# A branch merge on TensorE: plain float32 products in place of three products of rounded part and rest

## The chip, the cores and the metric

The kernel runs on one NeuronCore of a Trainium2 chip. The metric is the device time of one execution in microseconds. Three runs of the kernel before took 1980.82, 1991.40 and 1997.72 us; their median is 1991.4 us. The profile is that of one execution with a span, from its first instruction to its last, of 1975.9 us.

## The reference, cut to what matters

One layer of a hybrid model is applied to 512 latent tokens and 128 context tokens, 640 in all. Three branches (A: RWKV, B: neighbourhood attention, C: S5) each give 512 values per token. The merge projects each branch to 1024, weighs it with a gate, and sums:

```python
def merge_branches(y_a, y_b, y_c, zg, p):
    y = jnp.stack([y_a, y_b, y_c], axis=2)
    gates = jax.nn.sigmoid(zg.astype(F32)).reshape(zg.shape[:2] + (3, D_MODEL))
    merged = jnp.sum(jnp.einsum('btnc,ncd->btnd', y, p['w_branch']) * gates, axis=2)
    return merged @ p['w_out']
```

The change touches the `einsum` with `w_branch`, and nothing else of the arithmetic. All inputs are float32. After the merge come a residual with layer norm, a router and a mixture of 64 experts.

## The kernel before, in words

The program is a row of phases with a barrier of all engines between them. The phase of interest is `merge_phase`; the recurrence (`rwkv_phase`) runs before it, the residual and the router (`residual_router_phase`) after it. Instructions are issued on each engine in the order in which the code has them; engines wait for one another by semaphores.

The merge has 24 tiles, three branches (order B, C, A) by eight blocks of 128 output channels. A tile is a product of a 512 x 128 weight block (four blocks k of 128 x 128) with the branch's 512 x 640 values. Its result stays channel-major, 128 x 640, in PSUM: two halves of 320 columns in two banks, double buffered by tile. VectorE multiplies it with the tile's gate (L2374, L2375), writes it for the first branch into `mT`, and adds it there for the other two (L2378).

Before the change each product is made as three (`mm3`, L2115). ScalarE writes the weights rounded to the chip's short float32 form (`w_hi`, L2296) and GpSimd the rest (`w_lo`, L2240); for the branch's values ScalarE writes `y_hi` and VectorE `y_lo` (L2311, L2360 for the first branch in quarters; L2307, L2343 for the others, three and two tiles ahead). TensorE then sums hi x hi, hi x lo and lo x hi, 24 products of 320 columns per tile. PE waits before a tile for `g_wlo`, before a branch for `g_ylo`, and for the gate product of two tiles before (`g_pr`).

Between the tiles 1 to 5 TensorE also does other work: `turned`, four transposes that bring branch A's 128 tokens to channel-major, and up to tile 3 `gated`, a plain float32 product of 512 columns. VectorE's `finish` (L2351 to L2357) prepares these tokens; GpSimd makes its bonus term (L2242).

Loads: SP's queue holds a ring of four weight blocks (256 KB) and four gate tiles (320 KB). The load for tile t is issued when tile t - 4 has been used. Every third tile SP also loads a 512 KB piece of the next phase's weights (`wo`). ScalarE's queue issues six rows of the modulation (512 KB each, L2327), one per tile from tile 8 on, and at the end the kernel's input again (2048 KB and 512 KB, L2332, L2333).

Of the kernel before, what the change touches and what calls it, by code (L numbers as in the profile page):

```python
# [8 lines left out]
F32 = mybir.dt.float32  # L9
F32R = mybir.dt.float32r  # L10
I32 = mybir.dt.int32
U32 = mybir.dt.uint32
ACT = mybir.ActivationFunctionType
# [4 lines left out]
P = 128  # L18
# [2095 lines left out]

def mm3(nc, out, w_hi, w_lo, x_hi, x_lo, first, last):  # L2115


    nc.tensor.matmul(out, w_hi, x_hi, start=first, stop=False)
    nc.tensor.matmul(out, w_hi, x_lo, start=False, stop=False)
    return nc.tensor.matmul(out, w_lo, x_hi, start=False, stop=last)  # L2120


MERGE_ORDER = [(n, f) for n in (1, 2, 0) for f in range(D // P)]


def merge_buffers(nc, m, a, early):
# [33 lines left out]
    y_in = part(m.mods, "p a c d -> p (a c d)", 0, 2 * MT * N).rearrange("p (b k n) -> p b k n", b=2, k=MT)  # L2160
    m.y_in = [y_in[:, 0], y_in[:, 1]]
    m.m_w = part(m.h2T, "p k n -> p (k n)", 0, 4 * MIX).rearrange("p (r k c) -> p r k c", r=4, k=MT)
# [3 lines left out]
    m.f_bv = part(m.acc, "p t d -> p (t d)", 0, NT * MIX).rearrange("p (t h v) -> p t h v", t=NT, h=HEADS)  # L2166
    m.f_ya = part(m.x1, "p t d -> p (t d)", F_YA, MT * N).rearrange("p (k n) -> p k n", k=MT)
    return sum(tail), sum(out)


F_SO, F_YA = 2184, 2056


def merge_first(nc, m, a, sp):

    w, gs, y_in = m.m_w, m.m_gs, m.y_in[0]

    w_br = a["w_branch"].rearrange("n (k p) d -> n p k d", p=P)
    for t, (n, f) in enumerate(MERGE_ORDER[:4]):
        sp.dma_start(w[:, t], w_br[n, :, :, f * P:(f + 1) * P]).then_inc(m.g_land_w[t], 16)  # L2180
        if t == 0:
            for k in range(MT):
                sp.dma_start(y_in[:, k], m.y_dram[n, :, k]).then_inc(m.g_quarter[k], 16)
        sp.dma_start(gs[:, t], m.g_dram[n * (D // P) + f]).then_inc(m.g_land_s[t], 16)


def merge_phase(nc, m, a):

    FT = D // P
    NH = N // 2  # L2190
    ORDER = MERGE_ORDER
    LAST = len(ORDER)
    mT, w, gs, pr, y_in = m.mT, m.m_w, m.m_gs, m.m_pr, m.y_in
    bv, so, ya = m.f_bv, m.f_so, m.f_ya
    g2, gg_, gb = m.g2w, m.gng, m.gnb
    with ExitStack() as c2:
        def sb2(name, shape, dt=F32):
            return c2.enter_context(nc.sbuf_tensor(name, shape, dt))

        y_hi, y_lo = sb2("mg_yh", [P, 2, MT, N], F32R), sb2("mg_yl", [P, 2, MT, N], F32R)  # L2200
        w_hi, w_lo = sb2("mg_wh", [P, 2, MT, P], F32R), sb2("mg_wl", [P, 2, MT, P], F32R)
        pb_0, pb_1 = (c2.enter_context(nc.psum_tensor(x, [P, 2, 512], F32)) for x in ("ps_b0", "ps_b1"))
        ps_g = c2.enter_context(nc.psum_tensor("ps_fg", [P, 2, 512], F32))
        ps_t = c2.enter_context(nc.psum_tensor("ps_ft", [P, 2, 512], F32))
        (m.g_y2, m.g_yhi, m.g_ylo, m.g_whi, m.g_wlo, m.g_b_mm, m.g_pr, m.g_sum, m.o_w, m.o_x, m.o_g) = sems(
            nc, m, "g_y2 g_yhi g_ylo g_whi g_wlo g_b_mm g_pr g_sum o_w o_x o_g")
        (m.f_g_mm, m.f_bvd, m.f_y, m.f_t_mm, m.f_t, m.f_s_mm, m.f_s, m.f_out, m.f_dve) = sems(
# [5 lines left out]
        with nc.Block() as block:  # L2213

            @block.sync
            def _(sp):
                for t, (n, f) in enumerate(ORDER):
                    if t >= 4:
                        sp.wait_ge(m.g_wlo, t - 3)
                        sp.wait_ge(m.g_pr, t - 3)  # L2220
                    if t == 3:
                        sp.dma_start(y_in[1], m.y_dram[ORDER[FT][0]]).then_inc(m.g_y2, 16)
                        sp.wait_ge(m.f_s, 2)
                        sp.dma_start(a["new_rwkv"].rearrange("d h v k -> v d h k"), so[0:HD]).then_inc(m.f_out, 16)
# [7 lines left out]
            @block.gpsimd  # L2232
            def _(pool):
                G = nc.gpsimd
                BONUS = {0: (0, 1), 1: (2, 3), 2: (4,)}
                for t in range(LAST):
                    pool.wait_ge(m.g_whi, t + 1)
                    if t >= 2:
                        pool.wait_ge(m.g_b_mm, t - 1)
                    G.tensor_tensor(w_lo[:, t % 2], w[:, t % 4], w_hi[:, t % 2].bitcast(F32), ALU.subtract).then_inc(m.g_wlo, 1)  # L2240
                    for i in BONUS.get(t, ()):
                        G.tensor_tensor(bv[:, i], m.vt[:, i].rearrange("p (h v) -> p h v", h=HEADS),  # L2242
                                        m.bon[:, i].unsqueeze(2).to_broadcast([P, HEADS, HD]), ALU.mult).then_inc(m.f_bvd, 1)

            @block.tensor
            def _(pe):
# [21 lines left out]
                for t in range(LAST):  # L2268
                    b, y = t % 2, t // FT % 2
                    pe.wait_ge(m.g_wlo, t + 1)  # L2270
                    if t and t % FT == 0:
                        pe.wait_ge(m.g_ylo, MT + t // FT)
                    if t >= 2:
                        pe.wait_ge(m.g_pr, t - 1)
                    for o, sl in ((pb_0[:, b, 0:NH], slice(0, NH)), (pb_1[:, b, 0:NH], slice(NH, N))):
                        for k in range(MT):
                            if t == 0:
                                pe.wait_ge(m.g_ylo, k + 1)
                            last = mm3(nc, o, w_hi[:, b, k, :], w_lo[:, b, k, :], y_hi[:, y, k, sl], y_lo[:, y, k, sl],
                                       k == 0, k == MT - 1)  # L2280
                    last.then_inc(m.g_b_mm, 1)
                    if 1 <= t <= NT:
                        turned(t - 1)
                        if t + 1 < NT:
                            gated(t + 1)

            @block.scalar
            def _(act):
                A = nc.scalar.activation

                def rounded(t):

                    act.wait_ge(land[t % 4], 16 * (t // 4 + 1))
                    if t >= 2:
                        act.wait_ge(m.g_b_mm, t - 1)
                    A(w_hi[:, t % 2], w[:, t % 4], ACT.Identity).then_inc(m.g_whi, 1)  # L2296

                def branch(b):

                    if b == 1:  # L2300
                        act.wait_ge(m.g_y2, 16)
                        src = y_in[1]
                    else:
                        act.wait_ge(m.f_t, NT)
                        act.wait_ge(m.g_b_mm, FT)
                        src = ya
                    A(y_hi[:, b % 2], src, ACT.Identity).then_inc(m.g_yhi, 1)  # L2307
                rounded(0)
                for k in range(MT):
                    act.wait_ge(y_quarter[k], 16)  # L2310
                    A(y_hi[:, 0, k], y_in[0][:, k], ACT.Identity).then_inc(m.g_yhi, 1)  # L2311
                for d in range(2):
# [3 lines left out]
                for t in range(LAST):  # L2316
                    if t + 1 < LAST:
                        rounded(t + 1)
                    if 1 <= t <= NT:
# [3 lines left out]
                    if FT <= t < FT + len(ROWS):  # L2323
                        row, which, c = ROWS[t - FT]
                        if t == FT:
                            act.wait_ge(m.g_ylo, MT + 1)
                        act.dma_start(row[:, c], m.mods_dram[c, which * D:(which + 1) * D].partition_broadcast(P)).then_inc(m.o_g, 16)  # L2327
                    if t % FT == FT - 3 and t // FT < 2:
                        branch(t // FT + 1)
                act.wait_ge(m.g_ylo, MT + 2)  # L2330
                act.wait_ge(m.f_bvd, NT)
# [4 lines left out]
            def _(dve):  # L2336
                V = nc.vector
                link = Chain(dve, m.f_dve)

                def branch(b):  # L2340

                    dve.wait_ge(m.g_yhi, MT + b)
                    V.tensor_tensor(y_lo[:, b % 2], y_in[1] if b == 1 else ya, y_hi[:, b % 2].bitcast(F32),  # L2343
                                    ALU.subtract).then_inc(m.g_ylo, 1)

                def finish(i):
# [10 lines left out]
                    V.tensor_tensor(y, y, ps_g[:, i % 2, :], ALU.mult).then_inc(m.f_y, 1)  # L2357
                for k in range(MT):
                    dve.wait_ge(m.g_yhi, k + 1)
                    V.tensor_tensor(y_lo[:, 0, k], y_in[0][:, k], y_hi[:, 0, k].bitcast(F32), ALU.subtract).then_inc(m.g_ylo, 1)  # L2360
                for t, (n, f) in enumerate(ORDER):
# [11 lines left out]
                    o = mT[:, f] if t < FT else pr[:, b]  # L2373
                    V.tensor_tensor(o[:, 0:NH], gs[:, t % 4, 0:NH], pb_0[:, b, 0:NH], ALU.mult)  # L2374
                    V.tensor_tensor(o[:, NH:N], gs[:, t % 4, NH:N], pb_1[:, b, 0:NH], ALU.mult).then_inc(m.g_pr, 1)  # L2375
                    if t >= FT:
                        dve.wait_ge(m.g_pr, t + 1)
                        V.tensor_tensor(mT[:, f], mT[:, f], pr[:, b], ALU.add).then_inc(m.g_sum, 1)  # L2378
                    if t % FT == FT - 2 and t // FT < 2:
                        branch(t // FT + 1)  # L2380

# [855 lines left out]
```

## Time and profile before

| what | value |
|---|---|
| median of three runs | 1991.4 us (1980.82 to 1997.72) |
| span of the profiled execution | 1975.9 us |
| median of the runs less that span | 15.5 us |
| TensorE busy | 1807.8 us, 91% of the span |
| merge: first product starts to last product's start | 1149.74 to 1247.17 us |

What the page gives of the profiled execution is its span; what a run takes in addition before the first instruction and after the last lies outside it, and the three runs are 4.9, 15.5 and 21.8 us above the span. In rows of a timeline the first number is the start, the second the duration. TensorE's instructions overlap: the time that one costs is the distance to the next one's start, not its duration. A plain float32 product of the program stands in the trace as two MATMUL records with two weight loads; a product of the short form is one record.

### The profile page before, as it was taken

What the parts mean: (1) busy time and instruction counts of PE and PEld (TensorE: products, weight loads), DVE (VectorE), ACT (ScalarE), POOL (GpSimd) and SP (SyncE); (2) the same over time, 40 slices, a digit from 0 to 9 for tenths busy, and PEclk for the clock granted to TensorE, in tenths of its full rate; (3) what the DMA queues carried; (4) which work ended last, traced back from release to release, by engine and by line L of the source; (5) the groups of instructions that cost most, each with busy time, mean ns of one, the idle gap of its engine ahead of it and who ended that gap; (6) DMA issues with size and microseconds to landing.
All of it is one profiled execution on the core that took longest, in us unless ns stands there. A gap on an engine that the chain in (4) does not pass through costs nothing. (4 is left out here: it accounts for less than half of the span.)

```text
span 1975.9 us, 44998 instructions
## 1 busy us (share of the span) xinstructions
PE 1807.8 (91%) x18164; PEld 1295.6 (66%) x18164; DVE 1007.3 (51%) x2092; ACT 492.0 (25%) x935; POOL 673.6 (34%) x1023
## 2 busy tenths in 40 slices
PE   7989999989888999999999879997699999999967
PEld 2555655455656777777777769555677888878833
DVE  3768865728633664555565566457522222222228
ACT  2111132130033443443443322012112122221200
POOL 5518100000004434443444353222444455444530
PEclk9999999989989999999999989998899999999978
DMA  9133556664222232223120167402789999999956
GB/s 306 54 121 104 188 202 232 209 242 150 92 85 87 71 92 69 76 74 76 52 63 16 35 220 254 146 33 84 257 317 328 320 304 327 343 344 327 355 229 270
DMA packets 228096, 353.30 MB, mean 179 GB/s; under 512 B 38273, under 2 KB 156820, under 8 KB 224484
## 3 DMA queue, kind: packets, MB, share of 16 engines
q1 hardware_dynamic: 201070, 298.11, 44.4%
q0 software_dynamic: 23840, 42.65, 6.2%
q10 hardware_dynamic: 3030, 10.28, 1.4%
q8 instruction: 120, 1.97, 0.4%
q14 instruction: 36, 0.29, 0.0%
HBM read 305.80 MB, written 83.03 MB: 197 GB/s over the span
## 5 line engine op out<-in xcount | busy, mean ns | idle before, releaser
L2956 DVE TENSOR_TENSOR me_hh<-me_sg,ps_ju 128x128 f32<-128x128 f32 x76 | 21.9, 288 | 370.7 <-PE ps_jd L2908 357.7
L460 PE MATMUL ps_s<-hT,w_in_sb 128*128 128x512 f32 x432 | 193.9, 602 | 0.0
L2900 PE MATMUL ps_jg<-me_xT,me_wg 128*128 128x128 f32 x1216 | 151.3, 278 | 1.9 <-DVE me_hh L2956 1.9
L2900 PE MATMUL ps_ju<-me_xT,me_wu 128*128 128x128 f32 x1216 | 148.3, 275 | 0.0
L2908 PE MATMUL ps_jd<-me_wd,me_hh 128*128 128x512 f32 x304 | 144.3, 597 | 2.4 <-DVE me_yb L2962 2.4
L2900 PEld LDWEIGHTS ps_jg<-me_xT,me_wg 128*128 128x128 f32 x1216 | 144.7, 195 | 2.3 <-issue 2.2
L460 PEld LDWEIGHTS ps_s<-hT,w_in_sb 128*128 128x128 f32 x432 | 81.3, 193 | 93.0 <-issue 92.2
L2900 PEld LDWEIGHTS ps_ju<-me_xT,me_wu 128*128 128x128 f32 x1216 | 142.1, 192 | 0.0
L1356 PE MATMUL ps_gs<-hT,gt_w 128*128 128x512 f32 x240 | 137.1, 654 | 3.2 <-PEq L84 3.2
L2929 ACT ACTIVATE me_xT<-ps_jx 128x1024 f32<-128x1024 f32 x77 | 79.0, 1026 | 208.5 <-PE ps_jx L2891 204.3
L2848 POOL TENSOR_TENSOR me_scr<-me_scr 128x1 f32<-128x1 f32 x312 | 63.9, 205 | 179.4 <-DVE me_yb L2962 163.6
L2891 PEld LDWEIGHTS ps_jx<-ident,me_xg 128*128 128x128 f32 x616 | 79.4, 192 | 66.4 <-DMA me_xg<-h_dram,me_ids 35.2
L2100 POOL TENSOR_TENSOR rc_lj<-rc_l,rc_lev 128x256 f32<-128x256 f32 x100 | 79.1, 810 | 112.0 <-PE ps_c L1781 111.7
L930 DVE SCALAR_TENSOR_TENSOR ad_part<-w_ad_sb,c_silu,ad_part 128x256 f32<-128x256 f32 x224 | 105.2, 511 | 7.2 <-DMA w_ad_sb<-in_w_ada 3.7
L1162 POOL DMA_DIRECT2D out_new_s_re<-s_zz x1 | 0.6, 574 | 312.7 <-DVE s_zz L1226 312.7
L2891 PE MATMUL ps_jx<-ident,me_xg 128*128 128x128 f32 x616 | 84.8, 282 | 23.3 <-DMA me_xg<-h_dram,me_ids 23.2
L2856 POOL DMA_INDIRECT me_xg<-h_dram,me_ids x80 | 86.1, 1077 | 40.2 <-issue 37.7
L2962 DVE COPY me_yb<-ps_jd 128x1024 f32<-128x1024 f32 x76 | 92.7, 1220 | 4.0 <-PE ps_jd L2908 4.0
L2867 POOL DMA_INDIRECT yj_dram<-me_yb,me_outs x76 | 77.7, 1022 | 42.9 <-issue 42.9
L1357 PEld LDWEIGHTS ps_gp<-hT,gt_w 128*128 128x128 f32 x240 | 47.0, 196 | 60.6 <-issue 60.6
L2908 PEld LDWEIGHTS ps_jd<-me_wd,me_hh 128*128 128x128 f32 x304 | 52.1, 191 | 39.8 <-issue 36.6
L2536 PE MATMUL ps_mo<-mg_wo,mT 128*128 128x512 f32 x160 | 71.3, 606 | 3.4 <-PEq L84 3.4
(580 smaller groups left out, 3785.1 us busy)
## 6 DMA issues: line engine op xcount, KB each, us to landing
me_wg<-in_exp_w_gate SPq DMA_DIRECT2D x76, 512.0 KB
me_wu<-in_exp_w_up SPq DMA_DIRECT2D x76, 512.0 KB
me_wd<-in_exp_w_down SPq DMA_DIRECT2D x76, 512.0 KB
w_ad_sb<-in_w_ada SPq DMA_DIRECT2D x32, 512.0 KB
w_in_sb<-in_w_in SPq DMA_DIRECT2D x31, 512.0 KB
gt_w<-in_w_in SPq DMA_DIRECT2D x24, 512.0 KB, 4.5
cb_rows<-yj_dram SPq DMA_DIRECT2D x5, 2048.0 KB
zr<-in_w_ada SPq DMA_DIRECT2D x4, 2048.0 KB, 9.0
```

Of the source, the lines that this page charges most:

```text
L460: mm(ps_s[:, b, :], w_in[:, r, k, :], hT[:, k, 0:TS], start=(k == 0), stop=(k == KT - 1))
L930: last = V.scalar_tensor_tensor(o, x, r, o, ALU.mult, ALU.add)
L1356: nc.tensor.matmul(ps_s[:], w[:, t % WR, k, :], hT[:, k, 0:TS], start=(k == 0), stop=(k == KT - 1))
L2100: G.tensor_tensor(lj[:, g], lo[:, g], bc4(levc[:, d, j + 1]), ALU.mult).then_inc(m.c_lj, 1)
L2536: last = mm(ps_o[:, t % 2, ts512(h)], mT[:, k, t * P:(t + 1) * P], wo[:, k, ts512(h)], start=(k == 0), stop=(k == FT - 1))
L2856: G.indirect_dma_start(xg[:, s], None, m.h2_dram, bass.IndirectOffsetOnAxis(ids[:, s:s + 1], axis=0), bounds_check=N - 1, oob_is_err=False ...
L2867: G.indirect_dma_start(m.yj_dram, bass.IndirectOffsetOnAxis(outs[:, b:b + 1], axis=0), yb[:, b], None, bounds_check=N * TOPK - 1, oob_is_e ...
L2891: last = nc.tensor.transpose(ps_x[:, s % 2, k * P:(k + 1) * P], xg[:, s, k:D:KT], m.ident[:])
L2900: last = mm(o[:, 0:P], w[:, s, k, :], xT[:, s % 2, k, :], start=(k == 0), stop=(k == KT - 1))
L2908: last = mm(ps_d[:, ts512(h)], hh[:], wd[:, s, ts512(h)], start=True, stop=True)
L2929: nc.scalar.activation(xT[:, s], ps_x[:, s].rearrange("p (k c) -> p k c", k=KT), ACT.Identity).then_inc(m.j_xt, 1)
L2962: V.tensor_copy(yb[:, b], ps_d[:]).then_inc(m.j_y, 1)
```

## The change

`mm3`, the short form and all splitting are removed: 24 + 6 instructions on ScalarE, 24 on GpSimd, 6 on VectorE, and the semaphores between them. For each k TensorE makes one plain float32 product of 512 columns and one of 128, both with the weight block as it was loaded. PE waits for the loads themselves. The values of branch C and branch A get buffers of their own (`y2`, `ya`), in the room of the split's. The lines that the text speaks of:

```diff
-        y_hi, y_lo = sb2("mg_yh", [P, 2, MT, N], F32R), sb2("mg_yl", [P, 2, MT, N], F32R)
-        w_hi, w_lo = sb2("mg_wh", [P, 2, MT, P], F32R), sb2("mg_wl", [P, 2, MT, P], F32R)
+        y2, ya = sb2("mg_y2", [P, MT, N]), sb2("mg_ya", [P, MT, N])
+        y_in = (m.y_in, y2, ya)
...
-                        sp.wait_ge(m.g_wlo, t - 3)
+                        sp.wait_ge(m.g_b_mm, t - 3)
                         sp.wait_ge(m.g_pr, t - 3)
...
-                    b, y = t % 2, t // FT % 2
-                    pe.wait_ge(m.g_wlo, t + 1)
-                    if t and t % FT == 0:
-                        pe.wait_ge(m.g_ylo, MT + t // FT)
+                    b, y = t % 2, y_in[t // FT]
+                    pe.wait_ge(land[t % 4], 16 * (t // 4 + 1))
+                    if t == FT:
+                        pe.wait_ge(m.g_y2, 16)
+                    if t == 2 * FT:
+                        pe.wait_ge(m.f_t, NT)
                     if t >= 2:
                         pe.wait_ge(m.g_pr, t - 1)
-                    for o, sl in ((pb_0[:, b, 0:NH], slice(0, NH)), (pb_1[:, b, 0:NH], slice(NH, N))):
-                        for k in range(MT):
-                            if t == 0:
-                                pe.wait_ge(m.g_ylo, k + 1)
-                            last = mm3(nc, o, w_hi[:, b, k, :], w_lo[:, b, k, :], y_hi[:, y, k, sl], y_lo[:, y, k, sl],
-                                       k == 0, k == MT - 1)
+                    for k in range(MT):
+                        if t == 0:
+                            pe.wait_ge(y_quarter[k], 16)
+                        l = w[:, t % 4, k, :]
+                        nc.tensor.matmul(pb_0[:, b, :], l, y[:, k, 0:TS], start=(k == 0), stop=(k == MT - 1))
+                        last = nc.tensor.matmul(pb_1[:, b, 0:TP], l, y[:, k, TS:N], start=(k == 0), stop=(k == MT - 1))
...
                 for t in range(LAST):
-                    if t + 1 < LAST:
-                        rounded(t + 1)
...
                         if t == FT:
-                            act.wait_ge(m.g_ylo, MT + 1)
+                            act.wait_ge(m.g_b_mm, FT)
...
-                act.wait_ge(m.g_ylo, MT + 2)
                 act.wait_ge(m.f_bvd, NT)
                 act.dma_start(m.x1[:, 0:NT - 1], a["x_sample"].rearrange("(t p) d -> p t d", p=P)).then_inc(m.o_x, 16)
...
-                    V.tensor_tensor(o[:, 0:NH], gs[:, t % 4, 0:NH], pb_0[:, b, 0:NH], ALU.mult)
-                    V.tensor_tensor(o[:, NH:N], gs[:, t % 4, NH:N], pb_1[:, b, 0:NH], ALU.mult).then_inc(m.g_pr, 1)
+                    V.tensor_tensor(o[:, 0:TS], gs[:, t % 4, 0:TS], pb_0[:, b, :], ALU.mult)
+                    V.tensor_tensor(o[:, TS:N], gs[:, t % 4, TS:N], pb_1[:, b, 0:TP], ALU.mult).then_inc(m.g_pr, 1)
```

TensorE at the start of tile 0, before the change: the last two products of `gated`, then the first two of four steps k for the left half (`ps_b0`) and the first of the right half.

```order
L2263 MATMUL ps_ft<-ident,st 64x128 x8
L2250 MATMUL ps_fg<-rf_g2,lg 128x512 x2
L2118 MATMUL ps_b0<-mg_yh,mg_wh 128x320
L2119 MATMUL ps_b0<-mg_yl,mg_wh 128x320
L2120 MATMUL ps_b0<-mg_yh,mg_wl 128x320
...
L2118 MATMUL ps_b1<-mg_yh,mg_wh 128x320
L2119 MATMUL ps_b1<-mg_yl,mg_wh 128x320
L2120 MATMUL ps_b1<-mg_yh,mg_wl 128x320
```

The same place with the change (`mg_mods` holds branch B's values, `h2T` the ring of weight blocks).

```order
L2245 MATMUL ps_ft<-ident,st 64x128 x8
L2232 MATMUL ps_fg<-rf_g2,lg 128x512 x2
L2263 MATMUL ps_b0<-mg_mods,h2T 128x512
L2264 MATMUL ps_b1<-mg_mods,h2T 128x128
...
L2241 MATMUL ps_ft<-ident,yo 128x128 x4
L2232 MATMUL ps_fg<-rf_g2,lg 128x512
```

Per k a pair of 512 and 128 columns now stands where six products of 320 stood; a tile has four pairs, and what lies between the tiles (`ps_ft`, `ps_fg`) keeps its place.

ScalarE from tile 5 on, before the change (`mg_wh` is the rounded weights, `mg_mods<-mods_dram` a row of the modulation).

```order
L2307 ACTIVATE mg_yh<-mg_mods 128x2560
L2296 ACTIVATE mg_wh<-h2T 128x512 x3
L2327 DMA mg_mods<-mods_dram 128x1024
L2296 ACTIVATE mg_wh<-h2T 128x512
...
L2307 ACTIVATE mg_yh<-x1 128x2560
L2296 ACTIVATE mg_wh<-h2T 128x512 x9
L2332 DMA x1<-in_x_sample 128x4x1024
L2333 DMA x1<-in_x_prompt 128x1024
```

ScalarE's whole merge with the change.

```order
L2277 ACTIVATE me_xg<-ps_ft 64x512 x2
L2282 ACTIVATE mg_ya<-ps_ft 128x4x128 x5
L2288 DMA mg_mods<-mods_dram 128x1024 x6
L2290 DMA x1<-in_x_sample 128x4x1024
L2291 DMA x1<-in_x_prompt 128x1024
```

The six rows and the two loads of the input had 14 roundings and a branch's split between them; now nothing stands between them, and the first of the six waits for the end of tile 7.

## Rows read from the trace of the kernel before

**Rows 1.** The page, part 1: busy time, share of the span, instructions.

```profile
PE 1807.8 (91%) x18164; PEld 1295.6 (66%) x18164; DVE 1007.3 (51%) x2092; ACT 492.0 (25%) x935; POOL 673.6 (34%) x1023
```

**Rows 2.** Instructions grouped by line and form, 1140 to 1260: busy us, mean ns | idle before.

```profile
L2118 PE MATMUL ps_b<-mg_yh,mg_wh 128*128 128x320 f32 x192 | 62.3, 325 | 5.1 <-issue 2.1 <-DVE mg_yl L2360 1.7 <-POOL mg_wl L2240 1.3
L2120 PE MATMUL ps_b<-mg_yh,mg_wl 128*128 128x320 f32 x192 | 60.0, 312 | 0.0
L2119 PE MATMUL ps_b<-mg_yl,mg_wh 128*128 128x320 f32 x192 | 60.0, 312 | 0.0
L2240 POOL TENSOR_TENSOR mg_wl<-h2T,mg_wh 128x512 fp32r<-128x512 f32 x24 | 35.9, 1496 | 55.9 <-ACT mg_wh L2296 55.9
L2351 DVE TENSOR_TENSOR yo<-yo,rf_gng 128x512 f32<-128x512 f32 x5 | 5.7, 1147 | 0.0
```

**Rows 3.** Timeline of the merge: start us, us, instruction; first product, last product, what follows.

```profile
1149.74 0.71 PE L2118 MATMUL ps_b<-mg_yh,mg_wh 128*128 128x320 f32 x1
...
1247.17 0.31 PE L2120 MATMUL ps_b<-mg_yh,mg_wl 128*128 128x320 f32 x1
1247.52 0.49 DVE L2374 TENSOR_TENSOR me_xg<-h2T,ps_b 128x320 f32<-128x320 f32 x1 [1.77 <-PE ps_b L2120]
```

**Rows 4.** Timeline of VectorE: two gate products in a row, late in the stage.

```profile
1226.39 0.49 DVE L2374 TENSOR_TENSOR me_xg<-h2T,ps_b 128x320 f32<-128x320 f32 x1 [0.77 <-PE ps_b L2120]
...
1229.91 0.49 DVE L2374 TENSOR_TENSOR me_xg<-h2T,ps_b 128x320 f32<-128x320 f32 x1 [0.77 <-PE ps_b L2120]
```

**Rows 5.** Timeline of ScalarE: the copies of turned blocks, one per tile.

```profile
1160.02 0.60 ACT L2321 ACTIVATE x<-ps_ft 128x512 f32<-128x512 f32 x1 [3.27 <-PE ps_ft L2259]
...
1164.83 0.60 ACT L2321 ACTIVATE x<-ps_ft 128x512 f32<-128x512 f32 x1 [3.69 <-PE ps_ft L2259]
...
1174.46 0.60 ACT L2321 ACTIVATE x<-ps_ft 128x512 f32<-128x512 f32 x1 [3.70 <-PE ps_ft L2259]
...
1178.42 0.60 ACT L2321 ACTIVATE x<-ps_ft 128x512 f32<-128x512 f32 x1 [2.85 <-PE ps_ft L2259]
```

**Rows 6.** Timeline of TensorE: where its idle time lies in the merge.

```profile
1151.75 0.42 PE L2118 MATMUL ps_b<-mg_yh,mg_wh 128*128 128x320 f32 x1 [0.58 <-DVE mg_yl L2360]
...
1153.56 0.41 PE L2118 MATMUL ps_b<-mg_yh,mg_wh 128*128 128x320 f32 x1 [1.10 <-DVE mg_yl L2360]
...
1183.17 0.42 PE L2118 MATMUL ps_b<-mg_yh,mg_wh 128*128 128x320 f32 x1 [1.26 <-POOL mg_wl L2240]
...
1217.54 0.61 PE L2118 MATMUL ps_b<-mg_yh,mg_wh 128*128 128x320 f32 x1 [2.10 <-issue]
1217.94 0.47 PE L2119 MATMUL ps_b<-mg_yl,mg_wh 128*128 128x320 f32 x1
```

**Rows 7.** Stretch 1217 to 1222: us, engines' busy time, PEclk, DMA share, GB/s.

```profile
1217.00:1222.00 5.00, 4.46 (x20) 4.49 (x21) 2.22 (x4) 0.00 (x0) 1.57 (x1) 0.66 0.36 121
```

**Rows 8.** Timeline of TensorE in the gate stage: plain float32, 512 and 128 columns.

```profile
586.51 1.02 PE L1356 MATMUL ps_gs<-hT,gt_w 128*128 128x512 f32 x2
587.38 0.38 PE L1357 MATMUL ps_gp<-hT,gt_w 128*128 128x128 f32 x2
587.60 1.02 PE L1356 MATMUL ps_gs<-hT,gt_w 128*128 128x512 f32 x2
...
590.84 1.02 PE L1356 MATMUL ps_gs<-hT,gt_w 128*128 128x512 f32 x2
```

**Rows 9.** Timelines of SyncE, ScalarE and its queue: a weight tile's load, the wait, the input's load.

```profile
1202.35 0.38 SPq L2226 DMA_DIRECT2D h2T<-in_w_branch  x1
...
1209.31 0.63 ACT L2296 ACTIVATE mg_wh<-h2T 128x512 fp32r<-128x512 f32 x1 [1.47 <-DMA h2T<-in_w_branch]
...
1240.61 0.40 ACTq L2332 DMA_DIRECT2D x<-in_x_sample  x1
```

**Rows 10.** DMA queues, 1140 to 1260: packets, MB, share of 16 engines.

```profile
q1 hardware_dynamic: 21879, 23.24, 58.2%
q10 hardware_dynamic: 1536, 5.77, 13.4%
```

More of the change, by code:

```diff
@@ L9 @@
 F32 = mybir.dt.float32
-F32R = mybir.dt.float32r
 I32 = mybir.dt.int32
@@ L2112, in _ @@
                 fill.rest()
[L2115 to L2120, printed above, removed]
 MERGE_ORDER = [(n, f) for n in (1, 2, 0) for f in range(D // P)]
@@ L2160, in merge_buffers @@
     y_in = part(m.mods, "p a c d -> p (a c d)", 0, 2 * MT * N).rearrange("p (b k n) -> p b k n", b=2, k=MT)
-    m.y_in = [y_in[:, 0], y_in[:, 1]]
+    m.y_in = y_in[:, 0]
     m.m_w = part(m.h2T, "p k n -> p (k n)", 0, 4 * MIX).rearrange("p (r k c) -> p r k c", r=4, k=MT)
@@ L2166, in merge_buffers @@
     m.f_bv = part(m.acc, "p t d -> p (t d)", 0, NT * MIX).rearrange("p (t h v) -> p t h v", t=NT, h=HEADS)
-    m.f_ya = part(m.x1, "p t d -> p (t d)", F_YA, MT * N).rearrange("p (k n) -> p k n", k=MT)
     return sum(tail), sum(out)
-F_SO, F_YA = 2184, 2056
+F_SO = 2184
 def merge_first(nc, m, a, sp):
-    w, gs, y_in = m.m_w, m.m_gs, m.y_in[0]
+    w, gs, y_in = m.m_w, m.m_gs, m.y_in
     w_br = a["w_branch"].rearrange("n (k p) d -> n p k d", p=P)
@@ L2189, in merge_phase @@
     FT = D // P
-    NH = N // 2
     ORDER = MERGE_ORDER
     LAST = len(ORDER)
-    mT, w, gs, pr, y_in = m.mT, m.m_w, m.m_gs, m.m_pr, m.y_in
-    bv, so, ya = m.f_bv, m.f_so, m.f_ya
+    mT, w, gs, pr = m.mT, m.m_w, m.m_gs, m.m_pr
+    bv, so = m.f_bv, m.f_so
     g2, gg_, gb = m.g2w, m.gng, m.gnb
@@ L2204, in merge_phase @@
         ps_t = c2.enter_context(nc.psum_tensor("ps_ft", [P, 2, 512], F32))
-        (m.g_y2, m.g_yhi, m.g_ylo, m.g_whi, m.g_wlo, m.g_b_mm, m.g_pr, m.g_sum, m.o_w, m.o_x, m.o_g) = sems(
-            nc, m, "g_y2 g_yhi g_ylo g_whi g_wlo g_b_mm g_pr g_sum o_w o_x o_g")
+        (m.g_y2, m.g_b_mm, m.g_pr, m.g_sum, m.o_w, m.o_x, m.o_g) = sems(nc, m, "g_y2 g_b_mm g_pr g_sum o_w o_x o_g")
         (m.f_g_mm, m.f_bvd, m.f_y, m.f_t_mm, m.f_t, m.f_s_mm, m.f_s, m.f_out, m.f_dve) = sems(
@@ L2218, in _ @@
                     if t >= 4:
-                        sp.wait_ge(m.g_wlo, t - 3)
+                        sp.wait_ge(m.g_b_mm, t - 3)
                         sp.wait_ge(m.g_pr, t - 3)
                     if t == 3:
-                        sp.dma_start(y_in[1], m.y_dram[ORDER[FT][0]]).then_inc(m.g_y2, 16)
+                        sp.dma_start(y2[:], m.y_dram[ORDER[FT][0]]).then_inc(m.g_y2, 16)
                         sp.wait_ge(m.f_s, 2)
@@ L2234, in _ @@
                 G = nc.gpsimd
[L2235 to L2243, printed above, removed]
+                for i in range(NT):
+                    G.tensor_tensor(bv[:, i], m.vt[:, i].rearrange("p (h v) -> p h v", h=HEADS),
+                                    m.bon[:, i].unsqueeze(2).to_broadcast([P, HEADS, HD]), ALU.mult).then_inc(m.f_bvd, 1)
             @block.tensor
@@ L2289, in _ @@
                 A = nc.scalar.activation
[L2291 to L2311, printed above, removed]
                 for d in range(2):
@@ L2325, in _ @@
                         if t == FT:
-                            act.wait_ge(m.g_ylo, MT + 1)
+                            act.wait_ge(m.g_b_mm, FT)
                         act.dma_start(row[:, c], m.mods_dram[c, which * D:(which + 1) * D].partition_broadcast(P)).then_inc(m.o_g, 16)
-                    if t % FT == FT - 3 and t // FT < 2:
-                        branch(t // FT + 1)
-                act.wait_ge(m.g_ylo, MT + 2)
                 act.wait_ge(m.f_bvd, NT)
@@ L2338, in _ @@
                 link = Chain(dve, m.f_dve)
[L2340 to L2344, printed above, removed]
                 def finish(i):
@@ L2357, in finish @@
                     V.tensor_tensor(y, y, ps_g[:, i % 2, :], ALU.mult).then_inc(m.f_y, 1)
-                for k in range(MT):
-                    dve.wait_ge(m.g_yhi, k + 1)
-                    V.tensor_tensor(y_lo[:, 0, k], y_in[0][:, k], y_hi[:, 0, k].bitcast(F32), ALU.subtract).then_inc(m.g_ylo, 1)
                 for t, (n, f) in enumerate(ORDER):
@@ L2378, in _ @@
                         V.tensor_tensor(mT[:, f], mT[:, f], pr[:, b], ALU.add).then_inc(m.g_sum, 1)
-                    if t % FT == FT - 2 and t // FT < 2:
-                        branch(t // FT + 1)
 def norm_stats(V, dve, link, m, x, st, mv, sqv, sq, t):
```

## The prediction, as it was put on record

> **What bounds the kernel now.** I read the page's busy times first, then the merge alone by groups, then its timeline. TensorE is busy for 91% of the span, and no other compute engine for more than 51% [rows 1]; but its records overlap, so that a busy TensorE says little, and the stage has to be asked. In the merge three groups of 192 products of 320 columns carry the time, and the waits in front of them sum to 5.1 us only [rows 2]. The first product starts at 1149.74, the last at 1247.17, and VectorE's gate product of the last tile follows 0.35 us after that [rows 3]: the next phase begins when TensorE is through. Late in the stage two gate products in a row are 3.52 us apart, and VectorE has idled for TensorE in front of each [rows 4]. 24 products fill these 3.52 us at 0.1467 us each, so TensorE paces the stage, and VectorE, GpSimd and ScalarE work beside it.
>
> The stage's 97.58 us (1247.17 - 1149.74, and 0.15 for the last product) split as follows. 24 tiles of 3.52 us are 84.48. A tile followed by the transposes alone takes 3.96 (1178.42 - 1174.46), one with the 512-column product of the gate as well 4.81 (1164.83 - 1160.02) [rows 5]. So the transposes cost 0.44, five times (2.20), and that product 0.85, three times (2.55). What is left, 97.58 - 84.48 - 4.75 = 8.35 us, is stalls: TensorE idles 0.58 and 1.10 us for the rests of the first branch's values, 1.26 for a rest of weights, and 2.10 in front of the third branch [rows 6]. The last is called issue there; by the code it is the wait for that branch's rest. The granted clock is 0.66 in the stretch behind it, so part of it ran at 1.2 GHz and part at 2.4 [rows 7]; 68% at the lower level gives 0.66, and half of 3.4 us lost is 1.7. Idle and clock are 6.7 of the 8.35; the rest is small gaps that I don't name.
>
> **The change, part by part.** *Products.* The gate stage makes the very pair that the merge now makes: float32, 512 and 128 columns, with one weight block, k after k. Its 512-column parts start at 586.51, 587.60 and 590.84, the last being the fourth after the first: 4.33 us for four pairs, 1.0825 each [rows 8]. A merge tile has four pairs, so 4.33 us in place of 3.52; 24 tiles are 103.92 in place of 84.48: **+19.44 us**. The transposes and the 512-column product keep their place and price (4.75).
>
> *Stalls.* All 8.35 us hang on the split: its rests are no longer waited for, and without the 2.10 us of idling the clock has no cause to fall. **-8.35 us.** What is late next? The values of the first branch had all landed when ScalarE split them, before the first product; those of the third are the transposes' copies, made by tile 6 and needed at tile 16. I take no stall, and keep 0 to 2 us for the range, the upper end being the largest idle row.
>
> *Other engines.* ScalarE loses 30 instructions, GpSimd 24 of 1.50 us each (35.9 us) [rows 2], VectorE six. TensorE paces the stage, so nothing of this counts beyond the stalls above. VectorE reads the same 640 columns per tile, as 512 and 128 in place of 320 and 320. Before the transposes it has four instructions of 512 columns; at the dearest mean, 1.147 us [rows 2], they are 4.6 us, and two gate products at 0.49 make 5.6. The tile beside them takes 4.33 + 0.44 + 0.85 = 5.62, and VectorE begins a tile ahead, as no split stands in front of it. That is covered, barely at this price; without the cover 0.3 us per tile would be missing, five times.
>
> *SP's queue.* A ring slot is given free by the product and the gate product of four tiles before; the second was waited for already and comes later than the first. So each load is issued as before in terms of tiles, with 13 us (three tiles of 4.33) until TensorE needs it. In the busiest stretch a load issued at 1202.35 was the last thing that ScalarE waited for before 1209.31, 7.0 us [rows 9]. Covered.
>
> *ScalarE's queue.* This is the one thing that moves. The input's load, issued at 1240.61 [rows 9], and the six rows, one per tile, now all go out when tile 7 is done: 5.77 MB at once [rows 10]. That is the rival to watch (below); I take 0.
>
> **Sum:** 103.92 + 4.75 = 108.67 us in place of 97.58, **+11.1 us**. After the last product the path is as before: gate product, addition, barrier. On the profiled execution that is a span of 1975.9 + 11.1 = 1987.0. The median of the runs is 15.5 us above that span, and I add the same: 1991.4 + 11.1 = **2002.5 us**, 0.6% slower.
>
> A rule speaks for a larger loss. *FP8 and Floating Point Precision*, section *TensorE Precision Notes*, of the Trainium skill says that true float32 takes four passes through the array (high by high, high by low, low by high, low by low). The split has three of the four. Four passes at the split's price per column would be 4/3 of its products, which is the second rival below. The rows go another way, since a wider product pays less per column than one of 320.
>
> **The rivals.**
>
> *The loads starve TensorE.* In the stretch the SP queue's packets took 58.2% of 16 engines for 120 us, 1117 us over 21879 packets: 0.051 us each; ScalarE's 13.4%, 257 us over 1536: 0.167 us each [rows 10]. If each DMA engine takes turns packet by packet, ScalarE's 96 packets per engine let 96 of SP's through in 96 x 0.218 = 21 us. A tile needs 576 KB and a third of 512, 0.76 MB, which at 1.06 KB a packet is 45 per engine: 2.1 tiles arrive in 21 us, while TensorE uses 4.8, and three are in the ring. That is even, within a third of a tile. If one tile is missing, it is 4.3 us of idling, and behind such idling the clock falls as it did at 1217.54: 1.7 more, +17 us, 2008.5. Against it: loads took their 7.0 us beside a row of the modulation, too. Chance 0.09.
>
> The Trainium skill's *DMA: Bandwidth & Descriptors*, section *Queues, rings and completion order*, has each engine go round between queues with work, one packet at a time, which is the case worked out above; no row here shows the turns themselves.
>
> *Four products' worth at the split's price.* If plain float32 costs four times what a product of the short form costs per column, in the merge as nowhere else in the trace, a tile is 32 x 0.1467 = 4.69 us and the stage 112.7 + 4.75 = 117.4: +19.9 us, 2011. For it: the short form's own distance, 0.1467 for 320 columns. Against: the pair in the gate stage, at the same widths, is 1.08 [rows 8] and not 1.17. Chance 0.06.
>
> *Faster: plain float32 as one pass.* If the products here were made in one pass, a pair would be 2 x 0.1467 = 0.29 us, and TensorE's stage 28.2 + 4.75 = 33 us. VectorE would then set the pace: 24 times two gate products (0.98), five times the 4.6 of the preparation, and 16 additions of 1.77 (a tile of 3.52 less two products and 0.77 of idling [rows 4]): 23.5 + 23 + 28.3 = 74.8 us. The stage would gain 22.8, and the kernel take 1968.6. It decides below 0.967 us per pair ((97.58 - 4.75) / 96); above that the stage loses. Against it: in the gate stage each float32 product stands as two records (x2), and the pair takes 1.08 [rows 8]. Chance 0.03.
>
> *The change doesn't do what it says:* the order of TensorE's instructions has four pairs per tile and no third product, so I leave this no chance of its own.
>
> **How the numbers follow.** The forecast, +9 to +13 us, has 0.80; 0.02 is for what I don't see. A run of this kernel differs from the next by up to 0.85% (1980.82 to 1997.72), and a median of three by perhaps half of that, so that under 1% (20 us) can hardly be told from no change. The forecast lies within 1%, and the scatter carries some of it over: 0.73 within, 0.07 slower. Of the starved loads I put 0.05 within and 0.04 slower, of the four passes 0.03 each. With the faster rival that gives 0.03 faster, 0.83 within 1%, 0.14 slower. The range takes the forecast less the scatter at the lower end, 1991, and reaches over both slower rivals to 2014.
>
> **What would show it.** Right: tiles 4.33 us apart late in the stage; the first product at the same place in the span as before, the last some 108 us later; no idle row in front of a product above 0.6 us; the granted clock at full level through the stage; ScalarE's eight loads issued in a row near 1189. Wrong: idling in front of tiles 11 to 13 that ends with a weight load (first rival), tiles of 4.69 (second), tiles paced by VectorE (third). It would be wrong as a whole if another phase changed its length; I see nothing that would make one.

## The result: the change is about 1% slower, and the profile after shows where

Five runs of the changed kernel have a median of 2007.58 us (2000.24 to 2012.41), five of the kernel before beside them 1987.75 us (1980.82 to 1997.72). The ratio is 1.0097, with a 95% interval of 1.007 to 1.0124: slower by 14 to 25 us. In a later series it was 1.0125 (1.0098 to 1.0151). The forecast of 2002.5 us lies 5 us below the first median, and it said "within 1%". The time falls into the range, but on the account of the rival that had a chance of 0.09.

The profiled execution took 2012.41 us with a span of 2010.7. The page, part 1, against [rows 1]:

```profile
PE 1829.8 (91%) x17972; PEld 1270.7 (63%) x17972; DVE 982.0 (49%) x2086; ACT 470.3 (23%) x905; POOL 637.5 (32%) x999
```

TensorE is busy 22 us longer, the other engines less. This does not tell where. The merge does. Its first and last product and the first of the next phase, in TensorE's timeline (start us, duration us, instruction, idle before it), against [rows 3]:

```profile
1157.19 1.02 PE L2263 MATMUL ps_b<-mg_mods,h2T 128*128 128x512 f32 x2
...
1274.04 0.38 PE L2264 MATMUL ps_b<-mg_ya,h2T 128*128 128x128 f32 x2
1278.13 1.19 PE L2483 MATMUL ps_mo<-mg_wo,mT 128*128 128x512 f32 x2 [3.71 <-PEq L83]
```

From first to last are 116.85 us, against 97.43 before: +19.4, where the sum had 11.1. The distance of two gate products of VectorE, late in the stage, against [rows 4]:

```profile
1231.19 0.69 DVE L2323 TENSOR_TENSOR me_xg<-h2T,ps_b 128x512 f32<-128x512 f32 x1 [2.58 <-PE ps_b L2264]
...
1235.52 0.69 DVE L2323 TENSOR_TENSOR me_xg<-h2T,ps_b 128x512 f32<-128x512 f32 x1 [2.58 <-PE ps_b L2264]
```

4.33 us per tile, as forecast, and VectorE has idled for TensorE in front of each. The rest of the 116.85 stands in one place, in front of tile 12 (TensorE's timeline, against [rows 6]):

```profile
1213.64 0.38 PE L2264 MATMUL ps_b<-mg_y,h2T 128*128 128x128 f32 x2
1220.17 2.08 PE L2263 MATMUL ps_b<-mg_y,h2T 128*128 128x512 f32 x2 [6.14 <-DMA h2T<-in_w_branch]
1222.04 0.63 PE L2264 MATMUL ps_b<-mg_y,h2T 128*128 128x128 f32 x2
1222.46 1.92 PE L2263 MATMUL ps_b<-mg_y,h2T 128*128 128x512 f32 x2
1224.17 0.50 PE L2264 MATMUL ps_b<-mg_y,h2T 128*128 128x128 f32 x2
1224.50 1.02 PE L2263 MATMUL ps_b<-mg_y,h2T 128*128 128x512 f32 x2
```

TensorE idles 6.14 us for the weights of tile 12. The two pairs behind that start 2.29 and 2.04 us apart (1222.46 - 1220.17, 1224.50 - 1222.46) where 1.08 is the rule: 2.2 us more. The stretches of that time (us, busy time of PE, PEld, DVE, ACT, POOL, granted clock, DMA share, GB/s), against [rows 7], show the clock at its full level up to the idling, then a mean of 0.56 and 0.76, so partly 1.2 and partly 2.4 GHz:

```profile
1207.00:1212.00 5.00, 5.00 (x20) 2.83 (x19) 1.86 (x4) 0.00 (x0) 0.00 (x0) 1.00 1.03 416
1212.00:1217.00 5.00, 2.03 (x8) 0.98 (x6) 1.71 (x3) 0.00 (x0) 0.00 (x0) 1.00 1.03 408
1217.00:1222.00 5.00, 1.83 (x2) 0.84 (x3) 0.00 (x0) 0.00 (x0) 0.00 (x0) 0.56 1.07 395
1222.00:1227.00 5.00, 5.00 (x16) 2.83 (x15) 0.13 (x1) 0.00 (x0) 0.00 (x0) 0.76 0.48 172
```

The forecast's 108.5 us (24 x 4.33 + 4.75, less the 0.15 of the last product), 6.1 of idling and 2.2 at the lower clock are 116.8.

What kept the weights? The DMA engines are full until 1222 (share 1.03 to 1.07). ScalarE's queue had issued its burst (queues' timelines, against [rows 9]):

```profile
1196.76 3.44 ACTq L2288 DMA_DIRECT2D mg_mods<-mods_dram  x6
1200.24 0.61 ACTq L2290 DMA_DIRECT2D x<-in_x_sample  x1
1200.88 0.67 ACTq L2291 DMA_DIRECT2D x<-in_x_prompt  x1
...
1202.10 0.38 SPq L2214 DMA_DIRECT2D h2T<-in_w_branch  x1
```

The last row is the load of tile 12's weights. The list of DMA issues from 1200 to 1205 (KB each, us from issue to landing) has it at 18.0 us, beside the 7.0 of [rows 9]:

```profile
h2T<-in_w_branch SPq DMA_DIRECT2D x1, 256.0 KB, 18.0
```

And the queues from 1197.5 to 1215 (packets, MB, share of 16 engines; q10 is ScalarE's, q1 SP's), against [rows 10]:

```profile
q10 hardware_dynamic: 1259, 4.76, 73.8%
q1 hardware_dynamic: 1254, 1.36, 22.9%
```

As many packets of the one as of the other, but 3.8 KB each of ScalarE's and 1.1 of SP's: SP's queue, which holds TensorE's weights, gets 22% of the bytes. The equality of this stretch has two unlike parts. Until 1200 only ScalarE's queue moved packets (196), and up to 1202.5 SP's moved more than ScalarE's (350 and 164). From then on, 1202.5 to 1217.5, they go one for one:

```profile
q10 hardware_dynamic: 1099, 4.18, 74.3%
q1 hardware_dynamic: 1101, 1.43, 27.2%
```

The rest of the profiled span's +34.8 us lies ahead of the merge (first product 7.5 us later) and behind it (+7.9). Two executions of each kernel, below, show such differences without any change.

### The profile page after: what moved, and what is told of

Read it like the earlier page. It is cut to its first block and busy times, and to the rows that moved or that the text cites. A ratio compares the mean times of both kernels' runs of the same rounds, so it can differ in the third digit from the quotient of the medians.

```text
span 2010.7 us, 44508 instructions
## 1 busy us (share of the span) xinstructions
PE 1829.8 (91%) x17972; PEld 1270.7 (63%) x17972; DVE 982.0 (49%) x2086; ACT 470.3 (23%) x905; POOL 637.5 (32%) x999
```

## The experiments

Theory S (starved loads): the merge costs 11 us for its products, as forecast, and the burst in ScalarE's queue some 8 more, by its length. Rivals: the idle row is an accident of one execution; the input's load as such blocks the engines; plain float32 carries a further cost that pacing would not remove.

| kernel | first to last product, us | idle row, us | median, us (before's beside it) | ratio (95%) |
|---|---|---|---|---|
| before | 97.4 | 2.10 and smaller | | |
| the change | 116.9 | 6.14 | 2007.58 (1987.75) | 1.0097 (1.007 to 1.0124) |
| paced | 108.8 | none | 1994.13 (1984.53) | 1.0047 (1.0024 to 1.007) |
| rows at once, input late | 108.4 | none | 1997.87 (1984.53) | 1.0089 (1.0055 to 1.0123) |
| small packets | 108.4 | none | 2000.30 (1984.53) | 1.0092 (1.0057 to 1.0127) |
| input at once, rows late | 109.8 | 0.72 | 1997.10 (1985.53) | 1.007 (1.0045 to 1.0096) |
| the change again | 115.0 | 4.34 | 2011.52 (1985.53) | 1.0125 (1.0098 to 1.0151) |
| before again | 96.1 | 2.10 and smaller | one run | |
| mixed | 93.9 | 1.63 and 1.37 | 1984.54 (1984.53) | 1.0005 (0.9984 to 1.0027) |
| mixed, second version | 90.2 | none | 1979.82 (1985.53) | 0.9961 (0.994 to 0.9982) |

### Paced: one row per tile, the input at the end

```diff
-                        if t == FT:
-                            act.wait_ge(m.g_b_mm, FT)
+                        act.wait_ge(m.g_b_mm, t)
...
                 act.wait_ge(m.f_bvd, NT)
+                act.wait_ge(m.g_b_mm, LAST - 2)
```

> The change, with ScalarE's eight loads paced as before: one row of the modulation per tile from tile 8 on, the input behind tile 21. If the eight loads sent at once starved TensorE of tile 12's weights (turns by packet, or bytes), there is no idling in front of tile 12 and no cold clock behind it: first to last product 108.7 us instead of 117.1, the kernel about 8.5 us faster than the change and 11 us (0.6%) slower than before. If plain products outrun a ring of four blocks by themselves, the 6 us of idling stay.

Measured: 108.8 us, and no idle time in front of any product of the merge (groups by line: busy us, mean ns, idle before):

```profile
L2263 PE MATMUL ps_b<-mg_mods,h2T 128*128 128x512 f32 x64 | 33.2, 601 | 0.0
L2263 PE MATMUL ps_b<-mg_ya,h2T 128*128 128x512 f32 x64 | 32.8, 594 | 0.0
L2263 PE MATMUL ps_b<-mg_y,h2T 128*128 128x512 f32 x64 | 32.8, 594 | 0.0
```

The six rows go out over 22 us in place of 3.4, and the weights land 5.0 us (median) after their issue from 1196 to 1220. The ratio is 1.0047, +9 us (5 to 14). So the burst cost the stage 8.0 us, and what stays is the 11 of the sum.

### The burst cut in two: rows at once, or the input at once

The first keeps the six rows in a row after tile 7 and holds the input back; the second does it the other way round.

```diff
 (rows at once)
                 act.wait_ge(m.f_bvd, NT)
+                act.wait_ge(m.g_b_mm, LAST - 2)
                 act.dma_start(m.x1[:, 0:NT - 1], a["x_sample"]...
```

> The change, with the six rows sent at once as in it, and only the input (2.6 MB) behind tile 21. If DMA engines take turns by packet, 48 packets per engine let 48 of SP's through while they last, then SP has the engines to itself: tile 12's weights land in time, no idling, as fast as with all loads paced within 2 us. If the bytes in the way decide, about half of them are left and so is about half of the 6 us of idling.

```diff
 (input at once)
...
+                act.wait_ge(m.g_b_mm, FT)
                 act.wait_ge(m.f_bvd, NT)
                 act.dma_start(m.x1[:, 0:NT - 1], a["x_sample"]...
                 act.dma_start(m.x1[:, NT - 1], a["x_prompt"]...
+                act.wait_ge(m.g_b_mm, LAST - 8)
+                for row, which, c in ROWS:
+                    act.dma_start(row[:, c], ...
```

> The change, with the input's two loads (40 packets per DMA engine) alone in ScalarE's queue when tile 7 is done, and the six rows (48 packets per engine) all at once when tile 15 is done. Theory, what starves TensorE is the length of the queue, 88 packets per engine and more that take every second turn: with 40 at a time the turn-taking is over after 9 to 10 us and three tiles in the ring last for 13, so first product to last is 108 to 110 us, no idle row above 0.6 us, about 11 us above the kernel before. Rival, the input's load as such (2048 KB in one instruction) blocks the engines for SP's packets: one idle row of 2 us or more in front of tile 11 or 12, 112 to 118 us.

Measured: 108.4 us without an idle row, and 109.8 us with one of 0.72 (at most 0.6 was expected), not behind the input but behind the late rows:

```profile
L2263 PE MATMUL ps_b<-mg_ya,h2T 128*128 128x512 f32 x64 | 32.9, 595 | 0.7 <-DMA h2T<-in_w_branch 0.7
```

The input's load as such blocks nothing; that rival falls. With the rows alone at once no idling is left, where half of the 6 us was expected if the bytes in the way decide. The queues of the first of the two, from 1196.5 to 1206 and then from 1206 to 1211, show why half a burst does no harm:

```profile
q10 hardware_dynamic: 680, 2.51, 76.1%
q1 hardware_dynamic: 617, 0.52, 17.0%
```

```profile
q1 hardware_dynamic: 1167, 1.35, 73.9%
q10 hardware_dynamic: 184, 0.63, 31.1%
```

For 9.5 us SP's queue moves about as many packets as ScalarE's, 65 per microsecond. When ScalarE's 864 (680 + 184, so 54 per engine and not the 48 of the expectations) are nearly out it moves 233. The ratio of the rows at once, 1.0089, is above the paced kernel's although their stages are alike; the intervals overlap (1.0055 to 1.0123 and 1.0024 to 1.007), and I can name no cause for the difference. Its executions differ in their mean granted clock, 0.957 to 0.964, with the three longest at 0.957; what lowered it was not traced.

### Small packets: the same burst in pieces of 128 columns

```diff
...
-                        act.dma_start(row[:, c], m.mods_dram[c, which * D:(which + 1) * D].partition_broadcast(P)).then_inc(m.o_g, 16)
...
+                    for k in range(0, D, P):
+                        act.dma_start(row[:, :, k:k + P], m.mods_dram[:, which * D + k:which * D + k + P].partition_broadcast(P)).then_inc(m.o_g, 16)
```

(and `x_sample` in eight pieces of 128 columns)

> The change, with the same bytes sent at the same place, but rows and input cut into pieces of 128 columns, so that a packet has 512 bytes in place of 4096 (the 128 prompt tokens stay at 4096). Turns by packet: a turn given to ScalarE's queue lasts some 0.03 to 0.06 us in place of 0.15, tile 12's weights land within 8 us of their issue, no idling in front of tile 12, 8 us faster than the change. Bytes in the way: the same 5.8 MB are sent in packets that move fewer bytes per us, so the idling stays at 6 us or grows.

Measured: 108.4 us, no idle row. The queues from 1196 to 1206:

```profile
q1 hardware_dynamic: 1716, 1.93, 56.5%
q10 hardware_dynamic: 2630, 1.27, 43.4%
```

SP's queue now has 60% of the bytes where it had 22%. But the issuing itself changed (ScalarE's queue):

```profile
1189.54 24.53 ACTq L2287 DMA_DIRECT2D mg_mods<-mods_dram  x24
1214.11 14.89 ACTq L2291 DMA_DIRECT2D x<-in_x_sample  x8
```

33 loads took 41 us to issue where eight had taken 5, so the kernel is paced as well as cut small. That the packet's size decides is therefore not shown by this run: it agrees with it, no more.

### The change and the kernel before, profiled again

> The change as it is, in a second profiled execution. If the starved loads belong to the order of the program: first product to last 116 to 118 us again, with one idle row of about 2 us or more in front of tile 11, 12 or 13, ended by a weight load, and a time 15 to 23 us above the kernel before. If the idle row was an accident of one execution: 108 to 110 us, no idle row, and about 11 us above.

> The kernel before, in a second profiled execution. If the stage's time is its own and the rest of the program scatters: first product to last within 1 us of 97.4, with the recurrence and the experts some microseconds away from the first execution's. If the stage scatters as well: more than 2 us away.

The change again: 115.0 us, one idle row, tile 12 again:

```profile
1217.38 1.55 PE L2263 MATMUL ps_b<-mg_y,h2T 128*128 128x512 f32 x2 [4.34 <-DMA h2T<-in_w_branch]
```

The expectation for the stage was 116 to 118, so the size varies, between 4.3 and 6.1; the place does not, and it is no accident. The kernel was 19 to 30 us slower than the one before, where 15 to 23 were expected. Less 108.4 and 4.34, 2.2 us are left. Of these, 1.8 lie behind the idle row, where the pairs start 1.76, 2.14 and 1.12 us apart and the granted clock is 0.66 (1217 to 1222). Most of the rest lies in the stage's first pair, 1.40 us in place of 1.08, with a granted clock of 0.92 (1155.88 to 1160). The kernel before: 96.1, with the same idle time in front of the third branch as in [rows 6]. TensorE's timeline, and then the stretch from 1225 to 1230:

```profile
1229.14 0.38 PE L2118 MATMUL ps_b<-mg_yh,mg_wh 128*128 128x320 f32 x1 [2.10 <-issue]
```

```profile
1225.00:1230.00 5.00, 2.90 (x20) 2.66 (x20) 4.96 (x5) 0.63 (x1) 2.78 (x2) 1.00 0.52 187
```

This time the granted clock stayed at 1.00, where [rows 7] has 0.66, and the stage is 1.4 us shorter; within 1 us was expected. Outside the merge the two executions of this kernel differ more: the recurrence's first product to its last took 538.0 and 547.9 us, what follows the merge 728.7 and 734.0. In the change's two executions these are 544.9 and 542.5, 736.7 and 740.4. What follows the merge takes 730.7 us in the kernel with the rows at once and 737.4 in the mixed kernel below, which keeps the split: the scatter is as wide with either kind of product. So the +7.5 us ahead of the merge in the first pair and the +7.9 behind it are of the size of this scatter; what makes them stays open.

### Mixed: can the stalls be had without the float32 products?

The sum was a loss per tile and a gain in stalls. This kernel keeps the split for tiles 1 to 23, makes tile 0 as four plain pairs, and splits the later branches earlier and in quarters.

```diff
+                    if t == 0:
+                        for k in range(MT):
+                            pe.wait_ge(y_quarter[k], 16)
+                            nc.tensor.matmul(pb_0[:, 0, :], w[:, 0, k, :], y_in[0][:, k, 0:TS], ...
+                            last = nc.tensor.matmul(pb_1[:, 0, 0:TP], w[:, 0, k, :], y_in[0][:, k, TS:N], ...
...
 (ScalarE, tile: branch, quarter)
+                SPLIT = {2: (1, 0), 3: (1, 1), 4: (1, 2), 5: (1, 3), 8: (2, 0), 9: (2, 1), 10: (2, 2), 11: (2, 3)}
...
 (VectorE, a whole branch at once)
-                    if t % FT == FT - 2 and t // FT < 2:
-                        branch(t // FT + 1)
+                    if t in (6, 12):
+                        branch(t // 6)
```

> The split of the kernel before, without its stalls: tile 0 alone as plain float32 pairs (4.33 us, +0.81) while the first branch is split, and the other branches split in quarters well ahead. If the stage before lost 8.35 us to the split's waits and the clock, they go but for 0.8: first to last product 90 us instead of 97.6, the kernel 6 to 7.5 us (0.3 to 0.4%) faster than before. If those waits only hide a limit of VectorE or GpSimd, the gain is under 2 us.

Measured: 93.9 us, 3.6 less than before and not the 7.6 expected, and a time that can't be told from the kernel before (1.0005). A wait had taken the place of one removed (VectorE's and TensorE's timelines):

```profile
1187.03 3.95 DVE L2360 TENSOR_TENSOR mg_yl<-mg_mods,mg_yh 128x2560 fp32r<-128x2560 f32 x1
...
1191.08 0.39 PE L2118 MATMUL ps_b<-mg_yh,mg_wh 128*128 128x320 f32 x1 [1.37 <-issue]
```

VectorE's rest of the whole second branch ends at 1190.98 and TensorE goes on 0.1 us later; a second and longer wait lay behind it, 1.63 us for a rest of weights:

```profile
1217.58 0.42 PE L2118 MATMUL ps_b<-mg_yh,mg_wh 128*128 128x320 f32 x1 [1.63 <-POOL mg_wl L2249]
```

ScalarE's rounding had before that waited 5.77 us for a weight load that ended at 1215.55, while the rows were still being sent (1191 to 1209). The second version does the rests in quarters on VectorE too, and issues a row every second tile:

```diff
+                REST = {4: ((1, 0), (1, 1)), 5: ((1, 2),), 6: ((1, 3),), 10: ((2, 0),), 11: ((2, 1),), 12: ((2, 2),), 13: ((2, 3),)}
...
-                    if FT <= t < FT + len(ROWS):
-                        row, which, c = ROWS[t - FT]
+                    if t >= FT and t % 2 == 0 and t < FT + 2 * len(ROWS):
+                        row, which, c = ROWS[(t - FT) // 2]
```

> The kernel before, with tile 0 alone in plain float32, the later branches' splits in quarters on both ScalarE and VectorE, and the rows every second tile. Theory, the stalls hang on the split's late rests and can be had without giving up the short form: tile 0 costs 0.8 us more, the rest-of-branch idle rows (0.58, 1.10, 2.10 us and the one of 1.37 that was seen in front of tile 8) and the clock's fall go, so first product to last is 90 to 91.5 us (94.7 without idling is not reached: 23 x 3.52 + 4.33 + 4.75 = 90.0), 6 to 7.5 us under the kernel before, ratio 0.996 to 0.997. Rival, another late wait takes the place of each that goes (loads in the crowded stretch 1200 to 1215): 93 to 96 us, ratio 0.998 to 1.001.

Measured: 90.2 us with no idle row and the clock at its full level (the whole stage as one stretch, then its first group by line):

```profile
1159.00:1249.20 90.20, 90.20 (x595) 86.65 (x593) 72.42 (x89) 20.74 (x34) 34.74 (x26) 1.00 0.73 244
```

```profile
L2118 PE MATMUL ps_b<-mg_yh,mg_wh 128*128 128x320 f32 x184 | 58.4, 317 | 0.0
```

That is within 0.3 us of the floor of this mixed form, 23 x 3.52 + 4.33 + 4.75 = 90.0. Rests and rows were changed together, so the run does not show what each gave. The ratio is 0.9961 (0.994 to 0.9982): faster than the kernel before by 4 to 12 us, and than the change, run in the same series, by some 30 us (2011.52 less 1979.82).

## Why the prediction missed by 8 us, step by step

**Products, +19.44: held.** A tile takes 4.33 us in both executions of the change, and the three stages without an idle row (108.4, 108.4 and 108.8 us) are the forecast's 108.5. The gate stage's pair [rows 8] was the right price. The rival of four products at the split's price (4.69 a tile) is out, though its stage of 117.4 us is close to the measured 116.85: by the total alone it would have looked right. The Trainium skill's rule of four passes (*FP8 and Floating Point Precision*, section *TensorE Precision Notes*) still agrees with the trace: the pair's 1.0825 us, divided by four passes of 640 columns, are 0.423 ns a column, about one period of the 2.4 GHz level (0.417). What failed in that rival was carrying over the price of 320 columns. But the prediction's reason, that a wider product pays less, does not come out of its rows: by [rows 8] the 512 columns take 0.87 us and the 128 columns 0.22, in four passes 0.42 and 0.43 ns a column, while the short form's 320 columns pay 0.46. The narrow plain product is as cheap as the wide one; why the short form pays more, no run tested.

**Stalls, -8.35: held in size, but the sum is not a constant.** None of the split's idle rows is left. In the second execution of the kernel before they and the clock came to 7.0 us (96.1 + 0.15 - 84.48 - 4.75), since the same 2.10 us of idling cost no clock there.

**What is late next, 0 to 2 us, and ScalarE's queue, 0: this is the step that failed.** The term was 8.3 us in the first execution (6.1 idle, 2.2 clock) and 6.1 in the second (4.3 and 1.8), and pacing the queue took 8.0 out of the stage. The first rival had the mechanism, the place (tiles 11 to 13) and nearly the price: 4.3 + 1.7 for one missing tile. The turns by packet, which no row had shown, are now shown as far as counts can (1101 to 1099 packets; 1144 to 1120 in the second execution, from 1201.5 to 1216.5). With them the Trainium skill's rule of turns (*DMA: Bandwidth & Descriptors*, section *Queues, rings and completion order*) agrees. Its packet is a group of several descriptors, though, while the profile has 144 packets for a row's 128 pieces; equal counts do not show how many of these go at one turn.

Why did I give it 0.09? I made a balance over the whole burst: 2.1 tiles arriving and three in the ring against 4.8 used. What decides is the first tile that is not yet in the ring when the burst begins. When tile 7 is done, tile 8 is in use and the loads in the ring reach tile 10. Before tile 12 can start, all of tile 11, a whole piece of `wo` (and not the third of one that the balance had) and tile 12's weights must come through. A row of the modulation, 128 rows of 4096 bytes, is 144 packets (864 for six), 9 per engine: 8 of data and one more. Counted in that way a weight block (512 rows of 512 bytes) is 33 per engine, a gate tile and a piece of `wo` (128 rows each) 9. That makes 33 + 9 + 9 + 33 = 84 turns, at the prediction's own 0.218 us 18.3 us. That price held: 1101 packets in 15 us are 69 per engine, 0.218 us for each pair of turns. Counted from 1200, where SP's queue begins to move, the weights are due at 1218.3; TensorE was free at 1214.0. By the prediction's own price that is 4.3 us late; measured were 6.14 and 4.34. The count was made afterwards and is rough: SP's queue began faster than turn by turn (350 to 164), and by 1217.5 it had moved 1451 packets, more than 84 x 16 = 1344, yet the weights landed at 1220.1. What held the last of them stays open. The argument against, a load that took 7.0 us beside a row, was of one row of 9 packets per engine, not of 96.

**The base: wrong, and its error hid part of the miss.** I took 15.5 us as what a run takes around its span. It is 1.7 (2012.41 less 2010.7), and 1.5 to 1.8 in every other run that was profiled. The 15.5 was the scatter of executions: the span of 1975.9 came from a quick one. As the amount only brought the sum back to the median of three, it did no harm by itself. But that median, 1991.4, lies 3.7 us above the median of five beside the change, and this made a miss of 8.3 us in the stage one of 5.1 in the time: 1987.75 + 11.1 + 8.3 = 2007.2, measured 2007.58. That the time falls into the range is luck as far as the forecast goes: the forecast's own +9 to +13 did not contain the measured +19.8, and the range held because it reached over the slower rivals.

**The other engines held.** VectorE's preparation, costed at up to 1.147 us an instruction, took 0.69 beside the merge's tiles (means 0.69 to 0.86 with the round ahead of them), and the tiles waited for nothing.

The numbers: of the 0.80 for the forecast too much came from balances that ended "even". A balance that comes out even within its error is near one half, not 0.09, and with that the chance of slower by over 1% would have been well above 0.14.

## What to carry to other kernels

When waits that happened to space out transfers are removed, ask which loads they had kept apart, and count the packets that stand ahead of the first tile that isn't loaded yet; a balance over the whole burst hides the tile that starves. A queue of small packets beside one of large packets got half of the packets here and a quarter of the bytes (1.43 of 5.61 MB from 1202.5 to 1217.5). And where a change trades a per-tile price against stalls, try to remove the stalls alone: here that was the faster kernel.

## What the runs showed of the hardware that was not expected

VectorE's addition of 640 columns takes 0.825 us (mean of 16) in the change and 1.508 before (mean of 12, 1205 to 1250), where GpSimd subtracts beside it. In the mixed kernel two neighbouring meetings of VectorE's addition and GpSimd's subtraction show either engine lengthened (timeline of both):

```profile
1202.83 0.83 DVE L2396 TENSOR_TENSOR mT<-mT,me_xg 128x640 f32<-128x640 f32 x1
1202.91 1.91 POOL L2249 TENSOR_TENSOR mg_wl<-h2T,mg_wh 128x512 fp32r<-128x512 f32 x1 [2.45 <-ACT mg_wh L2313]
...
1206.20 1.30 POOL L2249 TENSOR_TENSOR mg_wl<-h2T,mg_wh 128x512 fp32r<-128x512 f32 x1 [1.39 <-ACT mg_wh L2313]
1206.35 1.83 DVE L2396 TENSOR_TENSOR mT<-mT,me_xg 128x640 f32<-128x640 f32 x1
```

Whichever starts first keeps its usual time and the other is longer by 0.6 to 1.0 us, as if they could not run at once; this was seen, and not tested by a run of its own.

Idling of 2.10 us was followed by a lower clock in one execution of the kernel before and by none in the other; behind 4.34 and 6.14 us it cost 1.8 and 2.2 us.
